# A hybrid convolution and attention layer on eight cores: values stored by head pair, gates behind the conv loop, and the mixing products on other steps

### What is the reference?

```python
# D_MODEL 2048, BATCH 4, SEQ 4096, 16 heads of 64, conv width 1024 and 31 taps
h = rms_norm(x, norm_g)
z = h @ w_in
a_val, a_glu, a_gate, q, k, v, b_gate = jnp.split(z, SPLIT_POINTS, axis=-1)

u = a_val * jax.nn.sigmoid(a_glu)
u = causal_depthwise_conv(u, conv_w, conv_b)
u = jax.nn.silu(layer_norm(u, conv_norm_g, conv_norm_b))
u = u @ conv_pw_w + conv_pw_b
y_a = u * jax.nn.silu(a_gate)

q = rms_norm(q, q_norm_g)     # by head
k = rms_norm(k, k_norm_g)
# for (window, dilation) in (128, 1), (512, 4), (2048, 16): each query attends to itself
# and to the keys d, 2d, ..., window behind it; the three outputs are mixed with weights
# proportional to their softmax denominators
o = dilated_attention_mixture(q, k, v)
y_b = o * jax.nn.silu(b_gate)

y = x + jnp.concatenate([y_a, y_b], axis=-1) @ w_out
```

### What was edited?

- `v_s` is stored by head pair: its rows for one pair lie one behind the other. A block is stored in 16 transfers with pieces of one pair's row (264 bytes) in place of 2 with whole rows (2112 bytes). The loads for one pair have runs of 16 or 8 rows for dilation 16 and runs of 4 rows for dilation 4, the latter as one transfer in place of four with another order of its tiles; dilation 1 keeps single rows.
- The conv gate's tiles 0 to 2 stand at the loop's end, 3 to 7 behind it, and ScalarE and VectorE take them after the norm's tiles 0 to 4. All q pairs follow after the norm.
- In attention the product of gate and inverse is made by GpSimd, between its weight loads; the factor 0.5 moves into the column of ones (now 2.0). The two products of a pair stand on two steps in place of one.
- TensorE waits for the identity alone before its first transpose, and for the other constants before the keys.

```diff
     kT_s = nc.dram_tensor("kT_s", [8, 128, 2 * TPC], BF16, kind="Internal").ap()
-    v_s = nc.dram_tensor("v_s", [2 * TPC, 8, 132], BF16, kind="Internal").ap()
+    v_s = nc.dram_tensor("v_s", [8, 2 * TPC, 132], BF16, kind="Internal").ap()
     h_s = nc.dram_tensor("h_s", [128, 16, TB], BF16, kind="Internal").ap()
...
+    ident_in = sg.make("ident_in", 16)
     consts_in = sg.make("consts_in", 16)
...
+        if i == 0:
+            e.wait_ge(*consts_in.at())
         proj(0, 0)
...
                 if tt == 0 and i in (0, 2):
-                    e.memset(ones_v, 1.0).then_inc(*(ones_set.tick(2) if i else ones_set.tick(0, 0)))
+                    e.memset(ones_v, 2.0).then_inc(*(ones_set.tick(2) if i else ones_set.tick(0, 0)))
                 if tt == 0 and i == 0:
...
         for h in range(2):
-            e.dma_start(out=v_s[blk * TB:(blk + 1) * TB].rearrange("(j t h) g e -> h j t (g e)", h=2, t=8)[h],
-                        in_=kvb["vnat"][64 * h:64 * h + 64].rearrange("p t g h e -> p t (g h e)")
-                        ).then_inc(*(v_stored.tick(blk) if h else v_stored.tick(blk, 0)))
+            for tt in range(8):
+                rows = sl(blk * TB + 2 * tt + h, 64, 16)
+                e.dma_start(out=v_s[:, rows, :].rearrange("g j e -> j g e"),
+                            in_=kvb["vnat"][64 * h:64 * h + 64, tt].rearrange("p g h e -> p g (h e)")
+                            ).then_inc(*(v_stored.tick(blk) if h and tt == 7 else v_stored.tick(blk, h, tt)))
         for hp in range(8):
...
             proj("val", c, 8)
-            if c >= 5:
-                proj("gate", c - 5, 10)
             proj("glu", c, 9)
...
                 stats(c - 2)
-        proj("gate", 3, 8)
+        proj("gate", 0, 8)
         stats(6)
-        proj("gate", 4, 9)
+        proj("gate", 1, 9)
         conv(7)
-        proj("gate", 5, 8)
+        proj("gate", 2, 8)
         stats(7)
-        proj("gate", 6, 9)
-        proj("gate", 7, 10)
+        for c in range(3, 8):
+            proj("gate", c, (9, 10, 8)[c % 3])
...
         for c in range(8):
-            if c >= 5:
-                gate(c - 5)
             if c:
...
                 squares(c - 1)
-        gate(3)
-        gate(4)
+        gate(0)
+        gate(1)
         squares(7)
-        gate(5)
+        gate(2)
         e.wait_ge(*P.done(("Q", blk)))
...
             m.then_inc(*vp_made.tick(blk, c))
-            if c in (1, 3):
-                gate(6 + c // 2)
-            if c >= 5:
-                q_act(e, blk, c - 5)
+            if c < 5:
+                gate(3 + c)
...
             ub = cvb["ubf"][c % 2]
-            if blk == 2 and c == 5:
-                e.wait_ge(*h_stored.at())
-            if c >= 5:
-                gated(c - 5)
             if blk == 2 and c % 4 == 0:
...
                 tap_weights(c + 1)
-        gated(3)
-        gated(4)
+        if blk == 2:
+            e.wait_ge(*h_stored.at())
+        gated(0)
+        gated(1)
         taken(7)
-        gated(5)
+        gated(2)
         mean, rstd, tmp = lnb["mean"], lnb["rstd"], lnb["tmp"]
...
                                    op1=ALU.mult).then_inc(*swish_made.tick(blk, c))
-            if c in (1, 3):
-                gated(6 + c // 2)
-            if c >= 5:
-                q_dve(e, blk, c - 5)
+            if c < 5:
+                gated(3 + c)
...
         if pat == 1:
-            return [(512 * v + col, n, 2 * TB + 2 * c + v + 512 * m, 4, 10 + 3 * (2 * c + v) + m, every, slice(v, v + 1), j)
+            return [(512 * v + col, n, 2 * TB + 2 * c + v + 512 * m, 4, 13 + 4 * m + 2 * c + v, every, slice(v, v + 1), j)
                     for v in range(2) for col, n, m, j in ((0, 128, -1, slice(0, 32)), (128, 256, 0, slice(0, 64)),
...
                 e.reciprocal(out=atb["rden"][hp % 2][:], in_=atb["den"][hp % 2][:]).then_inc(*rden_made.tick(blk, hp))
-            if k >= 15 and k % 6 == 3:
-                hp = (k - 15) // 6
-                inv = atb["inv"]
-                e.wait_ge(*inv_in.at(blk, hp))
-                e.scalar_tensor_tensor(out=inv[:], in0=atb["sgb"][hp % 2][:], scalar=0.5, in1=inv[:], op0=ALU.mult,
-                                       op1=ALU.mult).then_inc(*scale_made.tick(blk, hp))
-                e.wait_ge(*scale_made.now())
-                for h in range(2):
+
+            if k >= 12 and k % 6 in (0, 2, 3):
+                hp, inv = (k - 12) // 6, atb["inv"]
+                if k % 6:
+                    h = k % 6 - 2
                     rows = slice(64 * h, 64 * h + 64)
+                    e.wait_ge(*scale_made.at(blk, hp))
                     e.tensor_tensor(out=mixT[rows, 8 + hp, :], in0=acc_of(hp, h)[rows, :], in1=inv[rows, :],
...
                 key, cs = ("bg", blk, hp, half), slice(512 * half, 512 * half + 512)
+                if hp >= 2:
+                    e.wait_ge(*scale_made.at(blk, hp - 2))
                 e.wait_ge(*gate_tanh.at(blk, hp, half))
...
+    def attn_pool(e, blk, hp):
+
+        inv = atb["inv"]
+        for half in range(2):
+            e.wait_ge(*P.done(("bg", blk, hp, half)))
+        e.wait_ge(*inv_in.at(blk, hp))
+        e.tensor_tensor(out=inv[:], in0=atb["sgb"][hp % 2][:], in1=inv[:], op=ALU.mult).then_inc(*scale_made.tick(blk, hp))
+
     def attn_sp(e, blk):
...
             e.dma_start(out=vt[:, 21:37],
-                        in_=v_s[lo:e0, hp, :].rearrange("(p r) e -> p r e", r=16)).then_inc(*sig.tick(blk, hp, 5))
+                        in_=v_s[hp, lo:e0, :].rearrange("(p r) e -> p r e", r=16)).then_inc(*sig.tick(blk, hp, 5))
             e.dma_start(out=vt[:, 37:45],
-                        in_=v_s[e0:e0 + TB, hp, :].rearrange("(p r) e -> p r e", r=8)).then_inc(*sig.tick(blk, hp, 6))
+                        in_=v_s[hp, e0:e0 + TB, :].rearrange("(p r) e -> p r e", r=8)).then_inc(*sig.tick(blk, hp, 6))
...
             vt, sig = atb["vt"][hp % 2], vt_in[hp % 2]
-            for r in range(4):
-                e.dma_start(out=vt[:, 9 + 3 * r:12 + 3 * r],
-                            in_=v_s[sl(e0 - 512 + r, 384, 4), hp, :].rearrange("(m p) e -> p m e", p=128)
-                            ).then_inc(*sig.tick(blk, hp, 1 + r))
+            e.dma_start(out=vt[:, 9:21].rearrange("p (m r) e -> p m (r e)", r=4),
+                        in_=v_s[hp, e0 - 512:e0 + TB, :].rearrange("(m p r) e -> p m (r e)", p=128, r=4)
+                        ).then_inc(*sig.tick(blk, hp, 1))
...
             vt, sig = atb["vt"][hp % 2], vt_in[hp % 2]
-            e.dma_start(out=vt[:, 0:9], in_=v_s[e0 - 128:e0 + TB, hp, :].rearrange("(t p) e -> p t e", p=128)
+            e.dma_start(out=vt[:, 0:9], in_=v_s[hp, e0 - 128:e0 + TB, :].rearrange("(t p) e -> p t e", p=128)
                         ).then_inc(*sig.tick(blk, hp))
...
         def _(e):
-            e.wait_ge(*consts_in.at())
+            e.wait_ge(*ident_in.at())
             norm = norm_pe(e)
...
         def _(e):
-            for n, (dst, src) in enumerate(((ident, ident_d), (onesbd, onesbd_d), (onesq, onesq_d), (identq, identq_d),
+            e.dma_start(out=ident[:], in_=ident_d).then_inc(*ident_in.tick())
+            for n, (dst, src) in enumerate(((onesbd, onesbd_d), (onesq, onesq_d), (identq, identq_d),
                                             (vecq, vecq_d), (pwb05, pwb_d), (qkg, qkg_d), (flag, flag_d))):
-                e.dma_start(out=dst[:], in_=src).then_inc(*(consts_in.tick() if n == 7 else consts_in.tick(n)))
+                e.dma_start(out=dst[:], in_=src).then_inc(*(consts_in.tick() if n == 6 else consts_in.tick(n)))
             norm = norm_act(e)
...
                 conv_act(e, blk)
-                for hp in range(3, 8):
+                for hp in range(8):
                     q_act(e, blk, hp)
...
                 conv_dve(e, blk)
-                for hp in range(3, 8):
+                for hp in range(8):
                     q_dve(e, blk, hp)
...
             for n, (stage, blk, kind, i) in enumerate(loads):
+                if kind == "out" and i in (1, 2):
+                    for hp in range(4 * i - 4, 3 * i + 1):
+                        attn_pool(e, blk, hp)
+                if kind == "out" and i == 3:
+                    attn_pool(e, blk, 7)
                 if n < 2:
...
                 elif n == 2:
```

### Where does the old version spend its time?

The page is one execution under the profiler, slowest core; times in us unless marked ns, Lnnn a source line. Parts: engine busy times, 40 slices in busy tenths (PEclk is TensorE's granted clock), DMA queues, the critical chain, the costliest instruction groups (busy, mean ns, idle before and its releaser), DMA issues.

```text
span 1838.5 us, 28111 instructions; the slowest of 8 cores (1821.1 to 1838.5 us)
## 1 busy us (share of the span) xinstructions
PE 1622.1 (88%) x10912; PEld 837.4 (46%) x10912; DVE 692.2 (38%) x803; ACT 641.8 (35%) x808; POOL 39.2 (2%) x39
## 2 busy tenths in 40 slices
PE   1899999999998899968896899979999589969899
PEld 1444444444444555523464554435554234645444
DVE  1433333222113423351465652135333514656521
ACT  2536345243131111285275630001113752756200
POOL 0000000000000000000000000000000000000000
PEclk9999999999998999979998899989999799989999
DMA  9994344530390533757868549963437577675694
GB/s 198 230 226 107 75 111 109 141 102 24 67 152 27 81 58 62 111 118 150 125 134 157 129 94 269 243 124 66 84 60 103 124 143 110 138 149 136 118 243 122
DMA packets 237394, 230.85 MB, mean 126 GB/s; under 512 B 114000, under 2 KB 195920, under 8 KB 232912
## 3 DMA queue, kind: packets, MB, share of 16 engines
q1 hardware_dynamic: 157600, 140.50, 31.7%
q0 software_dynamic: 68272, 71.60, 26.4%
q10 hardware_dynamic: 11392, 16.95, 2.8%
HBM read 253.80 MB, written 46.66 MB: 163 GB/s over the span
## 4 chain that ended last, share of the span: by engine, by line
PE 58%; DMA 14%; ACT 9%; DVE 7%; SPq 5%; issue 5%; ACTq 0%; DVEq 0%; another core or an unknown queue 0%; POOLq 0%
PE PP L589 14%; PE PP L425 10%; PE PP L441 9%; PE PP L1191 9%; DMA wbuf<-w_in 3%; PE PP L671 3%; PE PP L617 3%; DMA den<-acc 2%; PE PP L896 2%; ACT pt L1052 2%; SPq L1122 2%; PE PP L1021 2%; PE PP L1005 2%; DMA sw_s<-swb 2%; PE PP L986 2%
## 5 line engine op out<-in xcount | busy, mean ns | idle before, releaser
L589 PE MATMUL PP<-hT,wbuf 128*128 128x512 bf16 x1536 | 345.5, 387 | 16.5 <-DVE ubf L790 6.9
L589 PEld LDWEIGHTS PP<-hT,wbuf 128*128 128x128 bf16 x1536 | 151.9, 99 | 202.0 <-issue 31.8
L1052 ACT ACTIVATE pt<-PP 128x1024 bf16<-128x1024 f32 x192 | 186.2, 1022 | 145.7 <-PE PP L986 86.7
L1191 PE MATMUL PP<-wbuf,mixT 128*128 128x512 bf16 x1024 | 225.0, 383 | 5.4 <-DVE mixT L1102 5.4
L1079 DVE TENSOR_TENSOR pt<-pt,masks 128x1024 bf16<-128x1024 bf16 x192 | 130.3, 690 | 94.9 <-ACT pt L1052 94.9
L1191 PEld LDWEIGHTS PP<-wbuf,mixT 128*128 128x128 bf16 x1024 | 100.7, 99 | 128.8 <-issue 11.1
L1005 PE MATMUL PP<-pt,vt 128*128 128x128 bf16 (+2 forms) x1728 | 107.2, 218 | 45.4 <-ACT acc L1060 24.8
L1021 PE MATMUL PP<-hT,wbuf 128*128 128x512 bf16 x512 | 135.4, 400 | 2.0 <-DVE mixT L854 2.0
L1005 PEld LDWEIGHTS PP<-pt,vt 128*128 128x128 bf16 x1728 | 94.2, 100 | 73.8 <-issue 54.6
L896 PE MATMUL PP<-hT,wbuf 128*128 128x512 bf16 x512 | 118.9, 389 | 9.5 <-DVE mixT L934 9.5
L708 ACT ACTIVATE th<-PP 128x1024 f32<-128x1024 f32 x16 | 16.4, 1023 | 294.2 <-PE PP L589 294.2
(11 more groups left out here) (93 smaller groups left out, 1594.6 us busy)
## 6 DMA issues: line engine op xcount, KB each, us to landing
wbuf<-w_in POOLq DMA_DIRECT2D x23, 2048.0 KB, 24.6
xt<-xe SPq DMA_DIRECT2D x64, 512.0 KB, 7.9
wbuf<-w_out POOLq DMA_DIRECT2D x8, 2048.0 KB, 20.0
xr<-xe SPq DMA_DIRECT2D x128, 128.0 KB, 5.7
out<-ot ACTq DMA_DIRECT2D x128, 128.0 KB, 6.8
kTw<-kT_s SPq DMA_DIRECT2D x16, 768.0 KB, 7.1
v_s<-vnat SPq DMA_DIRECT2D x8, 1056.0 KB, 12.7
vt<-v_s SPq DMA_DIRECT2D x16, 528.0 KB, 6.8
```

What stands on the lines that cost most here:

```text
L589: m = e.matmul(pair(key)[:, half * 512:half * 512 + 512], lhsT=wb[:, ck, (c % 4) * 128:(c % 4) * 128 + 128], rhs=hTA[:, ck, half * 512:hal ...
L1052: e.activation(out=atb["pt"][(2 * k + h) % 6][:], in_=pair(key)[:], func=AF.Exp, scale=0.125).then_inc(*P.freed(key))
L1191: m = e.matmul(bank(b), lhsT=mixT[:, c, tt * 128:(tt + 1) * 128], rhs=wb[:, c, :], start=(c == 0), stop=(c == 15))
```

### How long did it take before?

| what | value |
| --- | --- |
| time, median of 3 | 1841.82 us |
| the profiled execution | 1840.04 us, span 1838.5 us on the slowest core |
| cores | 1821.1 to 1838.5 us, mean granted clock 0.960 to 0.968 |
| TensorE, VectorE, ScalarE, GpSimd busy | 88%, 38%, 35%, 2% |
| chain of waits, share of the span | TensorE 58%, DMA 14%, ScalarE 9%, VectorE 7%, SyncE's queue 5%, issue 5% |
| one projection tile (32 products) in the chain | 6.92 us |
| DMA packets | 237394, of them 114000 under 512 B |
| first block: conv loop and first gates | 558 to 773 us |
| first block: norm and q | 773 to 876 us |
| first block: attention | 905 to 1103 us |

### What happened to the run time?

Change in run time: +4.9%.

The change took 1966.76 us, the median of 4 runs (1920.89 to 2001.15), where the kernel before took 1842.76 us. The ratio is 1.0491, with a 95% interval of 1.0352 to 1.063: slower by 5%. In some executions of either kernel the cores of one die ran at a lower clock and took longer; the ratio leaves these out, and compares 1920.89 and 1940.77 us with 1835.96 to 1843.69. The profiled execution took 1940.77 us.

The account below looks back on a forecast made before the run. TensorE, busy for 88% of the span, was taken as the bound, so only its waits could be won. Sum: 1842 - 30 + 4 - 36 - 6 + 4 = 1778 us, range 1745 to 1808, faster at 0.92.

Parts of the forecast that it names:

- The store: Value store in 264-byte pieces: about 27 us a block, key stores and x loads queue behind it; 4 us added.
- the risk: Split stores hold up the keys' scaling by 20 us in each of four blocks, ending at 1854 us; slower 0.04.
- Attention: Values' waits for accumulator copies, 24.8 + 20.5 us: split products, GpSimd inverse and long value loads take some 36 us.
- The q stage: Squares of q after the conv loop: earlier norm wins 30 us in two blocks; lost loop filler adds back 4.
- The start: TensorE's first wait, 33.8 us for the last constant, becomes a wait for the first x tile: 6 us won.

### Why was the prediction wrong?

The main cause of the 5% loss is the store of the values in 264-byte pieces. It holds up the stores of the keys behind it, and TensorE waits 152.6 us for scaled keys, where it waited 7.2 us before. With whole rows of 2112 bytes put back and all the rest of the change kept, that wait was 7.3 us and the kernel took 1792.95 us, 0.9782 of the kernel before (0.9748 to 0.9816). The layout alone, in the kernel before, brought a wait of 126.9 us. On core 0 the stages up to the keys grew by 120.4 us with the layout alone, by 5.7 with the rest alone, and by 159.8 with both; what the other 33.7 us are is open.

- **The store was mis-sized; this step failed.** I gave 27 us for a block's 2112 KB, from a load of 528 KB in pieces of the same length that landed in 6.8 us, and counted 4 us in all on TensorE. In the first block SyncE began to issue the store at 123.3 us and was held until 158.5, and the first key store, issued at 163.1, landed at 182.6: 59 us. The stages of norm, values and keys grew by 159.8 us. A load's landing time is no price for a store in the same pieces: by the packet records of the traces a 264-byte packet took 110 ns on average in the first block's store, and 23 ns in the value loads of the kernel before. 8192 of the former over 16 engines are 56 us. Nor was the queue counted out: with two key buffers, TensorE's projections can run ahead of a late key store by only two pairs.
- **The direction of the risk was right, its size not.** I named the held-up key scaling as the strongest way to lose, with 20 us in each of four blocks. TensorE's four long waits were 30.4, 24.7, 28.9 and 62.7 us, the last beside three weight loads.
- **It is the piece, not the number of transfers.** Whole rows in 16 transfers took 1791.84 us with the same 7.3 us of wait. Rows cut into 264-byte pieces with no spread over regions waited 107.9 us and took 1884.74 us; pieces of 528 bytes waited 33.4 us and took 1793.73 us. The Trainium skill, in DMA: Bandwidth & Descriptors, section Specifications, puts the smallest transfer for line rate at 512 bytes, with a read, a modification and a write below it. The runs do not bear out the full rate from there: over the first block's store the engines moved 65 GB/s in all with pieces of 264 bytes, 128 with 528 and 265 with 2112. The read below 512 bytes no run shows.
- **Out of SyncE's queue the loss shrinks, but does not go.** With the stores issued by GpSimd, TensorE's wait was 62.4 us and the time 1856.55 us. That run also moved the values in packets of some 2.8 KB, by their number and bytes, so the share of the queue alone is not shown.
- **Attention came as forecast.** I counted 36 us from the wait for the accumulator copies, which fell from 45.3 to 5.9 us; the 48 steps of scores took 147.3 and 148.7 us in place of 167.9 twice, 39.8 us less. TensorE's busy time there also fell by 10.2 us, at a mean granted clock of 0.99 of full speed for 0.93 and 0.92, which I had not counted. With the old value loads and the rest kept they took 157.4 and 151.9, with the new loads alone 158.0 and 160.7: both halves of the change contribute. The product on GpSimd takes 2.14 us where VectorE took 1.18. The wait at the end of attention grew from 5.4 to 14.7 us for the two blocks; in the first block's chain of waits the product is 0.9 us longer, and the inverse's last two transfers are 7.8 us longer (17.4 for 9.6).
- **The q stage gave most of what I counted, by another split.** I counted 26 us net for both blocks. From keys to the first scores the first block gained 1.2 us, from the last scores to the next block's first the second gained 20.9 us (7.6 and 34.0 with whole rows). Measured from the start of the conv stage on core 0, the first block's norm begins 14.8 us earlier, where I counted some 21. The first square of q comes 40.9 us behind the first norm tile's start (916.74 to 957.62), where it took 33.9; but the norm itself is done by then. The wait for the squares fell from 44.4 to 10.4 us, while the wait for the scaled q rose from 9.5 to 19.9 us. VectorE is behind the longest piece of it, in the norm's last tiles of the first block:

```profile
952.36 1.23 DVE L825 TENSOR_TENSOR y<-y,rstd 128x1024 f32<-128x1024 f32 x1
966.64 1.23 DVE L836 SCALAR_TENSOR_TENSOR swb<-th,vp 128x1024 bf16<-128x1024 f32 x1 [13.06 <-DMA sw_s<-swb]
```

  VectorE waits 13.06 us for the store of a norm tile two earlier, and the first scaled q comes after that in its order.
- **The start lost time.** I counted a gain of 6 us. The wait of 33.8 us for the last constant went, but TensorE's transposes then waited 34.8 us for x tiles (11.9 before) and its first value projections 16.3 us for weights (1.2 before). With whole rows put back the keys ended at 559.5 us, 5.7 us later than before. The DMA engines' busy share in the first 80 us is 1.06 before and 1.07 after: transfers fill that stretch in both.

Without the store's term my sum was 1842 - 30 + 4 - 36 - 6 = 1774 us; the run with whole rows, so without its cause, took 1792.95 us, with 25.6 us of the wait in attention back, since the loads went back too, and with 5.7 us lost at the start where 6 were counted as won.

### What carries over to other kernels?

A layout that turns short load pieces into long ones can do so at the store's cost: count the pieces on both sides, and price each side by a transfer of its own direction and length. Then ask what stands behind the slow transfer in its queue and how many buffers that has; here fewer packets in all, 202706 for 237394, went with 5% more time. Two pairs per piece, 528 bytes, already avoided most of the wait for the keys, 33.4 us for 152.6, and took 1793.73 us in its one run.

### What did the runs show of the hardware?

- A store can hold its issuing engine: in the first block SyncE took 35.17 us to issue 8192 pieces of 264 bytes in 16 transfers, 34.67 us in 32 transfers, 11.54 us for 4096 pieces of 528 bytes, and 10.36 us for 16 transfers of whole rows. In the last block, beside weight loads, the first of these took 74.69 us. GpSimd issued the same stores in 0.69 us each, but stood for 33.2 and 31.8 us before the last one or two in two of four blocks.
- Over the first block's store the DMA engines moved, with all other traffic, 65 GB/s with 264-byte pieces, 128 with 528-byte pieces and 265 with whole rows of 2112 bytes, at busy shares of 1.35, 1.23 and 0.94.
- In the first block's store a piece cost about the same time at 264, 528 and 2112 bytes: 110, 85 and 117 ns a packet on average. A loaded piece of 264 bytes took 23 ns.
- Stores that SyncE issues as 264-byte packets stand in the trace as packets of some 2.8 KB on average when GpSimd issues them.
